# A mixer and mixture-of-experts block on one core: the last expert's rows added on chip through a selection matmul, and the router stage without GpSimd's multiplications

## What was changed

The last expert's result is not scattered. ScalarE and VectorE split the gated rows into a high and a low part on chip, a 0/1 matrix made from the row numbers selects, for each of the four token tiles, which rows go where, and sixteen matmuls bring them into PSUM; VectorE adds them to the accumulator, which is loaded after the scatter of the last but one expert. The buffers `fin` move to the ring slots that are free first. The count is read into registers ahead of the last two experts, and one outer test stands around the further passes; a small matmul behind it signals that the last products are done. In the router stage VectorE makes all four tiles of `u` (before: two, the other two on ScalarE and GpSimd) and the low part of the first bias (before: GpSimd).

```diff
-    fin = [at(f"fin{t}", [P, D], F32, RING + 4096 * t) for t in range(TT)]
-    fin_g = at("fin_g", [P, D], F32, RING + 16384)
-    fin_junk = at("fin_junk", [P, D], F32, RING + 20480)
+    FIN = RING + 8192 * EXPERT_SLOT[0]
+    fin = [at(f"fin{t}", [P, D], F32, FIN + 4096 * t) for t in range(TT)]
+    fin_g = at("fin_g", [P, D], F32, FIN + 16384)
+    fin_junk = at("fin_junk", [P, D], F32, FIN + 20480)
+
+
+    last_hi = at("last_hi", [P, D], F32R, B + 16384)
+    last_lo = at("last_lo", [P, D], F32R, B + 24576)
+    last_sel = at("last_sel", [P, TT, P], F32R, R + 14464)
...
-            act.wait_ge(h_rms, 1)
-            for t in (2, 3):
-                A_(u2[t][:, :], h[:, t, :], ACT.Copy, scale=rms2[:, t:t + 1]).then_inc(u_scaled, 1)
-                if t == 2:
-                    turned(3)
+            turned(3)
...
-            for t in range(2):
+            for t in range(TT):
                 V.scalar_tensor_tensor(u2[t][:, :], h[:, t, :], rms2[:, t:t + 1], ffn_g[:, :],
                                        ALU.mult, ALU.mult).then_inc(u_made, 1)
...
-            for t in (2, 3):
-                if t == 2:
-                    pool.wait_ge(h_rms, 1)
-                else:
-                    pool.wait_ge(u_late, 1)
-                pool.wait_ge(u_scaled, t - 1)
-                G.tensor_tensor(u2[t][:, :], u2[t][:, :], ffn_g[:, :], ALU.mult).then_inc(u_late, 1)
-            pool.wait_ge(u_late, 2)
-            pool.wait_ge(b1_hi_done, 2)
-            G.tensor_scalar(b1_raw[E:2 * E, D:], b1_raw[E:2 * E, D:], 1.0, None, ALU.add
-                            ).then_inc(b1_raised, 1)
-            pool.wait_ge(b1_raised, 1)
-            G.tensor_tensor(b1_hl[E:2 * E, :], b1_raw[E:2 * E, :], b1_hl[E:2 * E, :].bitcast(F32),
-                            ALU.subtract).then_inc(b1_lo_done, 1)
-            pool.wait_ge(b1_lo_done, 1)
...
             def a_pass(base):
+                if later(base):
+                    scatter(E - 1, base - 1)
                 gather(0, base)
                 gather(1, base + 1)
                 if base == 0:
                     for i in range(2):
                         pool.wait_ge(acc_stored[i], 32)
                     pool.wait_ge(trash_stored, 16)
-                for e in range(E):
+                for e in range(E - 1):
                     if e + 2 < E:
                         gather(e + 2, base + e + 2)
+                    if e == E - 2 and not later(base):
+                        pool.wait_ge(count_made, 1)
+                        most.append(pool.value_load(n_max_u[0:1, 0:1], min_val=0, max_val=T))
                     scatter(e, base + e)
-                pool.wait_ge(scattered, 16 * (base + E))
+                pool.wait_ge(scattered, 16 * (base + E - 1))
 
             for i in range(2):
                 pool.wait_ge(u_stored[i], 16 * TT // 2)
+            most = []
             a_pass(0)
-            pool.wait_ge(count_made, 1)
-            most = pool.value_load(n_max_u[0:1, 0:1], min_val=0, max_val=T)
-            for b in range(1, TT):
-                with pool.If(most > b * P):
-                    a_pass(b * E)
+            with pool.If(most[0] > P):
+                for b in range(1, TT):
+                    with pool.If(most[0] > b * P):
+                        a_pass(b * E)
...
-                outputs(e, g, par, g * PER_EXPERT + (IT + (8 if last else 12)))
+                if not last:
+                    outputs(e, g, par, g * PER_EXPERT + (IT + 12))
...
             def a_pass(base, first):
+                if not first:
+                    outputs(E - 1, base - 1, 1, base * PER_EXPERT + (IT + 8 - PER_EXPERT))
...
+                if first:
+                    act.wait_ge(count_made, 1)
+                    most.append(act.value_load(n_max_u[0:1, 0:1], min_val=0, max_val=T))
...
+            with act.If(most[0] > P):
+                with act.Fori(1, TT) as b:
+                    with act.If(most[0] > b * P):
+                        a_pass(b * E, 0)
+            act.wait_ge(last_y_ps, 1)
+            for i in range(2):
+                A_(last_hi[:, 512 * i:512 * i + 512], bank[Y0 + i], ACT.Copy,
+                   scale=slot_gate[:, E - 1:E]).then_inc(last_hi_made, 1)
             for t in range(TT):
-                act.wait_ge(fin_loaded[t], 16)
+                act.wait_ge(fin_added, t + 1)
...
+            def bias_low():
+                dve.wait_ge(b1_hi_done, 2)
+                V.tensor_tensor(b1_hl[E:2 * E, 0:D], b1_raw[E:2 * E, 0:D], f(b1_hl[E:2 * E, 0:D]),
+                                ALU.subtract).then_inc(b1_lo_done, 1)
+                V.scalar_tensor_tensor(b1_hl[E:2 * E, D:], b1_raw[E:2 * E, D:], 1.0,
+                                       f(b1_hl[E:2 * E, D:]), ALU.add, ALU.subtract
+                                       ).then_inc(b1_lo_done, 1)
...
                 if first:
                     constants(2)
+                    bias_low()
...
                     if j == max(2, EARLY * first):
+                        if first:
+                            dve.wait_ge(b1_lo_done, 2)
                         x_part(base, 0, 0)
                         x_part(base, 0, 1, HT)
...
+                if first:
+                    dve.wait_ge(count_made, 1)
+                    most.append(dve.value_load(n_max_u[0:1, 0:1], min_val=0, max_val=T))
...
+            V.tensor_copy(last_row[:, :], slot_row[:, E - 1:E]).then_inc(last_row_made, 1)
+            dve.wait_ge(last_row_made, 1)
             for t in range(TT):
+                ins = V.tensor_scalar(last_sel[:, t, :], const["slots"], last_row[:, 0:1],
+                                      -float(P * t), ALU.subtract, ALU.is_equal)
+            ins.then_inc(last_sel_made, 1)
+            for i in range(2):
+                dve.wait_ge(last_hi_made, i + 1)
+                V.scalar_tensor_tensor(last_lo[:, 512 * i:512 * i + 512], bank[Y0 + i],
+                                       slot_gate[:, E - 1:E], f(last_hi[:, 512 * i:512 * i + 512]),
+                                       ALU.mult, ALU.subtract).then_inc(last_lo_made, 1)
+
+            def add(t):
+                dve.wait_ge(fin_loaded[t], 16)
+                dve.wait_ge(last_ps, t + 1)
+                b = FIN_BANK[t]
+                dst = fin[t][:, :].rearrange("p (n c) -> p n c", n=2)
+                V.tensor_tensor(dst, dst, psum[:, b:b + 2, :], ALU.add).then_inc(fin_added, 1)
+
+            def mean(t):
                 dve.wait_ge(fin_ssq, t + 1)
                 V.tensor_scalar(fin_rms_t[:, t:t + 1], fin_ssq_t[:, t:t + 1], 1.0 / D, EPS, ALU.mult,
                                 ALU.add).then_inc(fin_mean, 1)
+
+            def final(t):
                 dve.wait_ge(fin_rms, t + 1)
                 V.scalar_tensor_tensor(fin[t][:, :], fin[t][:, :], fin_rms_t[:, t:t + 1], fin_g[:, :],
                                        ALU.mult, ALU.mult).then_inc(fin_made, 1)
+
+            add(0)
+            add(1)
+            mean(0)
+            add(2)
+            mean(1)
+            dve.wait_ge(acc_loaded, 16)
+            final(0)
+            add(3)
+            mean(2)
+            final(1)
+            mean(3)
+            final(2)
+            final(3)
...
-                        pe.wait_ge(b1_lo_done, 1)
+                        pe.wait_ge(b1_lo_done, 2)
...
+                if first:
+                    pe.wait_ge(count_made, 1)
+                    most.append(pe.value_load(n_max_u[0:1, 0:1], min_val=0, max_val=T))
                 for par in range(2):
                     iteration(E - 2 + par, base + (E - 2 + par), pair0 + (PAIRS - 1), par, par == 1,
                               False)
 
             pe.wait_ge(pos_made, 1)
+            most = []
             a_pass(0, 0, 1)
-            pe.wait_ge(count_made, 1)
-            most = pe.value_load(n_max_u[0:1, 0:1], min_val=0, max_val=T)
-            with pe.Fori(1, TT) as b:
-                with pe.If(most > b * P):
-                    a_pass(b * E, b * PAIRS, 0)
+            with pe.If(most[0] > P):
+                with pe.Fori(1, TT) as b:
+                    with pe.If(most[0] > b * P):
+                        a_pass(b * E, b * PAIRS, 0)
+
+
+            MM(bank[XT][:, 0:TT], const["ones"], const["tokens"], start=True, stop=True
+               ).then_inc(last_y_ps, 1)
+            pe.wait_ge(last_sel_made, 1)
+            for t in range(TT):
+                for n in range(2):
+                    cols = slice(512 * n, 512 * n + 512)
+                    if t == 0:
+                        pe.wait_ge(last_lo_made, n + 1)
+                    MM(bank[FIN_BANK[t] + n], last_sel[:, t, :], last_hi[:, cols], start=True,
+                       stop=False)
+                    ins = MM(bank[FIN_BANK[t] + n], last_sel[:, t, :], last_lo[:, cols], start=False,
+                             stop=True)
+                ins.then_inc(last_ps, 1)
...
-                if t < 2:
-                    sp.wait_ge(u_made, t + 1)
-                else:
```

(35 more changed lines are left out.)

## What the kernel has to compute

```python
def moe_ffn(u, w_router, b_router, w1, b1, w2, b2):      # u = rmsnorm(h, norm_ffn_g)
    logits = (xt @ w_router + b_router)
    top_val, top_idx = lax.top_k(logits, 4)
    gate = jax.nn.softmax(top_val, axis=-1)
    # each expert e handles its rows xb: x_glu is the first, x_lin the second half of xb @ w1[e] + b1[e]
    hid = min(x_glu, 7) * sigmoid(1.702 * min(x_glu, 7)) * (clip(x_lin, -7, 7) + 1)
    ys = (hid @ w2[e] + b2[e]) * row_gate
    return segment_sum(ys, row_tok)                      # added up per token
h = h + moe_ffn(...)
return rmsnorm(h, norm_final_g)
```

## Baseline

| what | us |
|---|---|
| time, median of 3 runs (1517.78 to 1518.66) | 1517.9 |
| the profiled execution's own time | 1520.93 |
| its span | 1518.9 |
| TensorE busy with matmuls | 1431.8 (94%) |
| VectorE busy | 1237.6 (81%) |
| ScalarE busy | 987.1 (65%) |
| GpSimd busy | 168.7 (11%) |
| loads `fin<-acc_dram`, 512 KB each, median from issue to landing | 8.2 |

### One profiled run, no edit

How to read it: one execution, slowest core, us unless ns; L and a number is a source line. 1 busy time by engine, 2 the same in 40 slices (tenths; PEclk the granted TensorE clock), 3 DMA queues, 4 the chain that set the end, 5 groups by cost and what they waited for, 6 DMA issues and landing times.

```text
span 1518.9 us, 21224 instructions
## 1 busy us (share of the span) xinstructions
PE 1431.8 (94%) x7112; PEld 1193.7 (79%) x7112; DVE 1237.6 (81%) x1242; ACT 987.1 (65%) x907; POOL 168.7 (11%) x101
## 2 busy tenths in 40 slices
PE   6998879799999999999999999999999999999990
PEld 4796769678888888888888888888888888888870
DVE  6553863769999999899999999989999999999881
ACT  5232662357777777777777777777777777777761
POOL 0000110401111111111111111111111111111101
PEclk9998979789999999999999999999999999999995
DMA  7732012579999999999999999999999999999924
GB/s 272 217 120 99 1 54 101 190 293 365 374 375 377 371 370 377 370 369 374 375 374 371 374 375 374 374 370 376 368 369 371 371 374 377 366 374 375 375 68 140
DMA packets 74242, 469.34 MB, mean 309 GB/s; under 512 B 9174, under 2 KB 11639, under 8 KB 22999
## 3 DMA queue, kind: packets, MB, share of 16 engines
q1 hardware_dynamic: 64982, 435.24, 75.4%
q0 software_dynamic: 9216, 33.56, 8.4%
HBM read 443.60 MB, written 25.16 MB: 309 GB/s over the span
## 4 chain that ended last, share of the span: by engine, by line
PE 87%; DVE 5%; DMA 4%; ACT 2%; issue 2%; POOL 0%; SPq 0%; POOLq 0%; ACTq 0%; DVEq 0%
PE psum L935 23%; PE psum L936 23%; PE psum L941 23%; DMA band_dram<-band_rows 2%; PE psum L950 2%; PE psum L972 2%; PE psum L1599 2%; PE psum L980 2%; PE psum L1601 2%; PE psum L1600 2%; PE psum L961 2%; PE psum L1620 1%; PE psum L1622 1%; PE psum L1621 1%; DMA fin<-acc_dram 1%
## 5 line engine op out<-in xcount | busy, mean ns | idle before, releaser
L558 DVE TENSOR_TENSOR w_lo<-ring,w_hi 128x2048 fp32r<-128x2048 f32 x384 | 876.0, 2288 | 103.3 <-ACT w_hi L549 102.9
L549 ACT ACTIVATE w_hi<-ring 128x2048 fp32r<-128x2048 f32 x384 | 735.5, 1916 | 158.8 <-PE psum L941 144.1
L935 PE MATMUL psum<-w_hi,xe_hi 128*128 128x512 f32 x1024 | 410.6, 401 | 0.8 <-issue 0.8
L936 PE MATMUL psum<-w_hi,xe_lo 128*128 128x512 f32 x1024 | 402.0, 393 | 0.0
L941 PE MATMUL psum<-w_lo,xe_hi 128*128 128x512 f32 x1024 | 276.4, 392 | 0.2 <-DVE w_lo L558 0.2
L941 PEld LDWEIGHTS psum<-w_lo,xe_hi 128*128 128x128 f32 x1024 | 192.7, 188 | 42.6 <-DVE w_lo L558 0.6
L935 PEld LDWEIGHTS psum<-w_hi,xe_hi 128*128 128x128 f32 x1024 | 193.3, 189 | 41.6 <-issue 1.6
L936 PEld LDWEIGHTS psum<-w_hi,xe_lo 128*128 128x128 f32 x1024 | 193.3, 189 | 39.5
L935 PE MATMUL psum<-w_hi,hid_hi 128*128 128x512 f32 x512 | 205.7, 402 | 1.4 <-DVE hid_lo L825 1.4
L936 PE MATMUL psum<-w_hi,hid_lo 128*128 128x512 f32 x512 | 200.0, 391 | 0.0
L639 POOL DMA_INDIRECT xe<-u_dram,slot_token x32 | 74.4, 2324 | 583.7 <-DVE slot_row L800 576.3
(11 more groups left out here) (238 smaller groups left out, 1472.3 us busy)
## 6 DMA issues: line engine op xcount, KB each, us to landing
ring<-stream SPq DMA_DIRECT2D x399, 1024.0 KB, 7.3
acc_dram<-h SPq DMA_DIRECT2D x5, 512.0 KB, 5.6
h<-x SPq DMA_DIRECT2D x1, 2048.0 KB, 10.2
u_dram<-u SPq DMA_DIRECT2D x4, 512.0 KB, 2.7
fin<-acc_dram SPq DMA_DIRECT2D x4, 512.0 KB, 8.2
y<-fin SPq DMA_DIRECT2D x4, 512.0 KB, 2.6
band_dram<-band_rows SPq DMA_DIRECT2D x1, 1532.0 KB
bias<-band_dram SPq DMA_DIRECT2D x1, 1024.0 KB, 5.6
```

The source lines that it names most:

```text
L549: nc.scalar.activation(w_hi[parts][:, :], ring[ringslot][:, :], ACT.Copy).then_inc(hi_done, 1)
L558: nc.vector.tensor_tensor(w_lo[parts][:, :], ring[ringslot][:, :], w_hi[parts][:, :].bitcast(F32), ALU.subtract).then_inc(lo_done, 1)
L935: MM(outs[n], xh[:, k0 + i, :], wh[:, i, cols], start=(first and i == 0), stop=False)
L936: MM(outs[n], xl[:, k0 + i, :], wh[:, i, cols], start=False, stop=False)
```

## Timing with the edit

Run time went down by 1.2%.

The changed kernel takes 1499.1 us (median of four runs, 1497.96 to 1502.12) against 1518.3 us for the kernel before (median of four runs; the 1517.9 us above is that of three of them), so the medians are 19.2 us apart. The ratio is 0.9879, with a 95% interval of 0.9866 to 0.9891: 1.2% faster. The profiled execution is the 1502.12 us one, with a span of 1500.3 us; the profiled one of the kernel before took 1520.93 us, with a span of 1518.9 us.

The account below looks back on a forecast made before the run. TensorE was taken as the limit to the last expert's end, then a serial 35.5 us tail with TensorE idle. Tail -15.5, router -4.7 and register read +1.6 gave about -18.5 us: 1499.5 us, between 1494 and 1506.

Parts of the forecast that it names:

- a tail 15.5 us shorter: Behind the last expert: the serial tail falls from 35.5 us to 20, a gain of 15.5.
- a router stage 4.7 us shorter: Before the first gather: VectorE's 1.81 and 3.40 us operations fall to about 0.3 and 0.2, saving 4.7 us.
- a register read on TensorE that costs 1.6 us: Ahead of the last two experts: TensorE's read of the count into a register adds 1.6 us.
- The two causes: Tail loses the last scatter, its wait and the loads (15.5 us); router's VectorE operations no longer run beside GpSimd (4.7 us).
- The mechanism: Tail: scatter, wait and loads leave it, the accumulator being on chip before the last expert ends; gain 15.5 us.
- The steps from the first evacuation to the last multiplication: New tail: high and low parts 2.1 us, first tile's matmuls 1 us, VectorE's additions, multiplications and small means 11 us.
- the first addition: New tail: preceded by high and low parts, 2.1 us, and 1 us of matmuls for the first tile.
- the jump over the later passes: In front of the new tail, now on the path: 1.6 us, estimated from GpSimd's 6.5 us for a read and three jumps.
- The store behind the last multiplication: End of the new tail: the store takes 4.3 us, as before.
- The cause: Router stage: two VectorE operations took 1.81 and 3.40 us while GpSimd was multiplying; without GpSimd about 0.3 and 0.2.
- three terms: Whole kernel: tail 15.5 us shorter, router stage 4.7 us shorter, TensorE's register read 1.6 us longer.

## Looking back

### Why the prediction came out at the right total, and where its terms were off

The main cause of the 19.2 us is the serial tail behind the last expert: with the last scatter, the wait for it and the reload of the accumulator taken out of it, the tail went from 36.6 to 19.8 us. With that part of the change alone the kernel was 16.5 us faster (1502.3 against 1518.8 us); with the router part alone 5.1 us (1513.6 against 1518.8 us). Together these make 21.6 us, and the intervals of the three ratios are too wide to tell that from 19.2.

The forecast was 1499.5 us, from a tail 15.5 us shorter, a router stage 4.7 us shorter and a register read on TensorE that costs 1.6 us; the median was 1499.1 us. The two causes were right. That the total is met within 0.4 us is luck: in the traces the three stages together gave 22.7 us instead of 18.6, and the start of the kernel, which the forecast left out, took 4.1 us back.

- **The tail: forecast 15.5 us, measured 16.8.** The mechanism was right. The steps from the first evacuation to the last multiplication were put at 14.1 us and took 14.4 (1482.4 to 1496.8): 3.8 us instead of 3.1 to the first addition, with half the clock for TensorE in 3 us of it, and 10.6 instead of 11 from there on. Too dear was the jump over the later passes, 1.6 us from GpSimd's 6.5 us for a read and three jumps: TensorE lost 0.44 us to it, and 0.40 us to the small matmul behind it. The store behind the last multiplication took 3.5 us instead of 4.3.
- **How the tail's gain divides.** With only GpSimd's read of the count put ahead and one test around three, 6.6 us between the scatter's landing and the first load became 2.8, and the kernel was 3.6 us faster. With the whole change, but the accumulator loaded only after the last expert, the tail was 23.7 us: loading it meanwhile is worth 3.9 us. No run takes the other 9 us apart; read from the traces they are the last scatter's 6.2 us to landing and the serial start of the norm, less the on-chip addition.
- **The router stage: forecast 4.7 us, measured 5.5.** The cause was named rightly: VectorE took 1.81 and 3.40 us for operations of 0.29 and 0.17 us while GpSimd worked on two inputs. (The forecast has GpSimd multiplying both times; beside the 3.40 us it was subtracting, 4.51 us from 288.57 us.) With the low part of the bias alone given back to GpSimd the stage was 39.7 us instead of 33.6, and a 128x16 subtraction took 4.21 us instead of 0.17, ending with GpSimd's operation. What was missed: a third VectorE operation, beside GpSimd's one-input addition (0.47 to 0.17), logits 0.35 us earlier and a gather that landed 0.6 us sooner, less 0.4 us between the gates and the slot masks. "SBUF — State Buffer" of the Trainium skill, section "SBUF: two separate sides", states that a VectorE operation with two SBUF inputs and a GpSimd operation that reads SBUF exclude each other for a whole instruction, whoever starts first. With GpSimd's two-input operations the traces agree (4.21 us beside 4.49). Beside its one-input addition they do not agree on the whole instruction, as the rows below show: in the trace before, that addition ran from 285.66 to 288.49 us; the comparison that makes `pick`, with two SBUF inputs, took its usual 0.69 us inside it, and a 128x16 subtraction was longer by 0.3 us only.
- **The register read on TensorE: forecast a loss of 1.6 us, measured none.** This step failed. The experts took 1172.3 us with it and 1172.8 without, and 1171.5 us in the kernel before with the reads alone moved ahead; over all eight traces they took 1171.5 to 1172.8 us, with the read or without.
- **Not forecast: the start of the kernel.** The stages behind the additions to `h` gained 22.7 us (5.5, 0.5 and 16.8); the part ahead of them, which the change leaves alone, ended 4.1 us later in the profiled execution. Of that 1.4 us stood before 70 us. Another 2.5 us came with a fall of the clock granted to TensorE, 0.57 and 0.74 in 70 to 80 us after a wait for VectorE of 3.3 us, where it was 1.00 before after one of 2.7: two VectorE operations that were 5.81 us apart in each of the three traces without a fall were 8.29 us apart in this one.
- **What brings the fall stays open.** The clock fell in all four traces with the changed tail and in that with the reads moved on every engine, and not in the kernel before, nor with the router part or GpSimd's read alone changed. So it fell in all five kernels that read the count ahead on every engine, but with one trace of each that is a hint and no proof. The wait's length does not decide it: with the bias back on GpSimd the wait was 2.6 us and the clock was 0.66, and with the reads moved on every engine it was 2.7 us and 0.66. Nor need the other executions have it: of the changed kernel's four, the traced one had a mean granted clock of 0.976 and a span of 1500.3 us, the others 0.979 and 1496.1 to 1497.4 us. Single traces of this part end anywhere from 267.5 to 275.1 us. Whether the change brings the fall, and how, no run shows.

The kernel before, VectorE beside GpSimd's one-input addition:

```profile
285.66 2.83 POOL L626 TENSOR_SCALAR b_raw<-b_raw 32x1024 f32<-32x1024 f32 x1
...
286.26 0.47 DVE L441 TENSOR_TENSOR gexp<-top 128x16 f32<-128x16 f32 x1
...
287.64 0.69 DVE L450 TENSOR_TENSOR pick<-main,top_f 128x512 f32<-128x512 f32 x1
```

### What to carry to other kernels

A tail behind the last matmul is worth reading event by event: each trip to DRAM and back (6.2 us for a scatter to land, 7.8 us for loads) and each read and jump of an engine's program on the chain (3.8 us of them gone, 3.6 us of time gained) counts, and work that only the last item needs can be done on chip while the rest is loaded under that item. Keep GpSimd's two-input operations away from a stretch where VectorE runs a chain of small ones: one of 4.5 us held up a 0.17 us operation for 4 us. When a forecast lands on the total, compare stage by stage all the same: here three terms missed by 0.8 to 2.1 us, all to one side, and a stage that was not forecast took 4.1 us the other way.

### What the runs showed of the hardware

- While GpSimd multiplied two tiles of `u`, a VectorE addition of two 128x128 inputs did not end before it. In the four traces with the old router stage the addition took 1.12, 1.81, 2.23 and 2.36 us, depending on when it had started, and each time ended 0.14 to 0.16 us behind GpSimd's multiplication; without that multiplication it took 0.29 us.
- One jump over the later passes came with 0.44 us of idle on TensorE (0.20 to 0.94 us in the traces of the four kernels with the changed tail), 3.35 us on VectorE (3.04 and 3.30 us in two others of these traces, but 0.25 us in the one with the loads held back) and, in the kernel with GpSimd's control alone moved, 2.6 us on GpSimd. "Runtime: NRT & Kernel Launch" of the Trainium skill, section "Instruction fetch mechanics", says that a taken branch out of the window of fetched instructions stalls for a fetch. The traces show the idle time of each engine, but not what fills it.
- The granted clock fell to 0.50 for 3 us after TensorE, at 1.00 in the 10 us from 1470 us, had waited 2.1 us in all (0.44 and 1.66), broken only by one small product. In the kernel with the changed tail alone the same waits (0.44 and 1.65 us) were followed by a granted clock of 1.00 and selection matmuls of about 0.40 us, and its tail was 1.1 us shorter; so the same code is met with both levels.
